# RWKV tiles of a two-layer trunk: another split of the next tile's preparation on VectorE, and another place for its token shift on TensorE

### What does this kernel compute?

```python
def token_shift(z, mu):
    zp = jnp.pad(z, ((0, 0), (1, 1), (0, 0)))
    return z + mu * (0.5 * (zp[:, :-2] + zp[:, 2:]) - z)

def rwkv_prepare(z, p):
    z = token_shift(z, p['rwkv_mu'])
    r, k, v, w_f, w_b, a_f, a_b, g_in = _split(z, RWKV_SPLITS)   # 3 x 256, then low-rank columns
    g = jax.nn.sigmoid(g_in) @ p['rwkv_g2']
    kk = heads(k * p['rwkv_k_k'])
    kk = kk / jnp.maximum(jnp.sqrt(jnp.sum(kk * kk, -1, keepdims=True)), 1e-12)
    for d, (w_lo, a_lo) in enumerate(((w_f, a_f), (w_b, a_b))):
        log_w = -jax.nn.softplus(-(p['rwkv_w0'][d] + jnp.tanh(w_lo) @ p['rwkv_w2'][d])) - 0.5
        decay = jnp.exp(-jnp.exp(log_w))
        a = jax.nn.sigmoid(p['rwkv_a0'][d] + a_lo @ p['rwkv_a2'][d])
        k_d = k * (1 + (a - 1) * p['rwkv_k_a'])                  # the keys
        dirs.append((heads(decay), kk * heads(a), heads(k_d)))
    ...
def rwkv_readout(y, prep, p):
    ...
    bonus = sum(jnp.sum(r * k_d * r_k, -1, keepdims=True) for _, _, k_d in dirs) * v
    return (yn + bonus).reshape(B, L, RWKV_WIDTH).astype(g.dtype) * g

# wkv_scan, both directions: S = S * w - (S kk) b + v k;  y = S r
```

### What does the change do?

On TensorE, the first segment of the next tile's preparation (the token shift, line 992; for the last tile the turn of a mix tile) moves from between the two level-1 products to between `mats(0)` and `mats(1)` of d = 1. On VectorE the last addition of the token shift is split: the low-rank columns come first and release ScalarE, the other 768 columns (512 in the narrow tiles) are added one segment later, behind the level-2 addition. The keys and the bonus (lines 2027 to 2033) move from the segment behind level 5 to the one behind level 4. The shift's semaphore then counts two per tile, and those who wait for it count so too.

```diff
-                sp.wait_ge(rs["zs_ready"], NT * (l + 1))
+                sp.wait_ge(rs["zs_ready"], 2 * NT * (l + 1))
...
                         mats(0)
                         if d == 1:
+                            next(ahead, None)
                             pe.wait_ge(R["mats_used"], used + 1)
...
-                            if lv == 1 and d == 0:
-                                next(ahead, None)
...
                 def low_rank(i):
-                    act.wait_ge(R["zs_ready"], seen(R["zs_ready"]))
+                    act.wait_ge(R["zs_ready"], seen(R["zs_ready"], 2) - 1)
...
                     part = (b - a) // 2
-                    V.tensor_tensor(zs[:, a:a + part], pb[:, 6, 0:part], rb["mu"][:, a:a + part], ALU.mult)
-                    step(V.tensor_tensor(zs[:, a + part:b], pb[:, 7, 0:part], rb["mu"][:, a + part:b], ALU.mult))
-                    V.tensor_tensor(zs[:, a:b], zs[:, a:b], zr[:, i, a:b], ALU.add).then_inc(R["zs_ready"], 1)
-                    dve.wait_ge(R["zs_ready"], sent(R["zs_ready"]))
+                    ranks_at = 3 * RW
+                    V.tensor_tensor(zs[:, a + part:b], pb[:, 7, 0:part], rb["mu"][:, a + part:b], ALU.mult)
+                    step(V.tensor_tensor(zs[:, a:a + part], pb[:, 6, 0:part], rb["mu"][:, a:a + part], ALU.mult))
+                    V.tensor_tensor(zs[:, ranks_at:b], zs[:, ranks_at:b], zr[:, i, ranks_at:b], ALU.add).then_inc(R["zs_ready"], 1)
                     yield
+                    V.tensor_tensor(zs[:, a:ranks_at], zs[:, a:ranks_at], zr[:, i, a:ranks_at], ALU.add).then_inc(R["zs_ready"], 1)
+                    dve.wait_ge(R["zs_ready"], sent(R["zs_ready"], 2))
...
                     V.tensor_tensor(arr[:, 2], xwa[:, 1], over_dirs(kk), ALU.mult)
-                    yield
+                    if i == 0:
+                        yield
                     step(V.scalar_tensor_tensor(arr[:, 3], xwa[:, 1], -1.0, over_dirs(rb["k_a"]), ALU.add, ALU.mult))
...
                         V.tensor_tensor(heads(rb["bonus"][:, i, :]), heads(v_), over_heads(st[:, RH:2 * RH]), ALU.mult)
-                    if i == 0:
-                        yield
+                    yield
                     dve.wait_ge(R["cum_sum"], seen(R["cum_sum"]))
```

### What did one profiled run look like?

One profiled execution on the slowest core, in us unless ns is written; L12 is line 12 of the kernel. 1 busy time (PEld: TensorE's weight loads), 2 busy tenths in 40 slices (PEclk: granted clock), 3 DMA queues, 4 the chain that ended last, 5 costly groups with the idle time before them and its releaser, 6 DMA issues.

```text
span 2220.2 us, 40816 instructions
## 1 busy us (share of the span) xinstructions
PE 1839.5 (83%) x15763; PEld 1069.9 (48%) x15763; DVE 728.9 (33%) x1613; ACT 359.6 (16%) x818; POOL 399.1 (18%) x601
## 2 busy tenths in 40 slices
PE   5998898888979989887885788888679988888882
PEld 3444476664535444444442355676444444444441
DVE  4102266655551111111112834675551111111114
ACT  0001442220111111110100014332111101110110
POOL 0000001210022322222231000111022322233221
PEclk9999999999999999999998899999779999999996
DMA  9885000003078999999996830100359999999994
GB/s 376 321 339 174 0 33 18 12 3 148 29 314 345 417 416 413 408 406 404 409 411 242 325 97 1 49 3 13 129 223 369 415 414 414 413 406 407 398 387 164
DMA packets 135619, 569.72 MB, mean 257 GB/s; under 512 B 24160, under 2 KB 34512, under 8 KB 101568
## 3 DMA queue, kind: packets, MB, share of 16 engines
q1 hardware_dynamic: 113472, 530.03, 60.2%
q0 software_dynamic: 22016, 37.83, 4.6%
HBM read 562.41 MB, written 40.98 MB: 272 GB/s over the span
## 4 chain that ended last, share of the span: by engine, by line
PE 43%; DMA 22%; SPq 16%; DVE 12%; issue 4%; ACT 3%; POOL 0%; POOLq 0%; DVEq 0%; ACTq 0%
DMA arena<-in_exp_w_up_dram 17%; SPq L760 9%; PE pb L925 7%; SPq L763 6%; PE pb L1433 5%; PE pb L1430 4%; PE pb L1111 3%; DMA arena<-in_ada_w_dram 2%; PE pb L1450 2%; PE pb L867 2%; PE pb L1181 1%; PE pb L956 1%; PE pb L1038 1%; PE pb L959 1%; PE pb L992 1%
## 5 line engine op out<-in xcount | busy, mean ns | idle before, releaser
L1433 PE MATMUL pb<-arena 128*64 128x256 f32 x3712 | 460.7, 402 | 116.0 <-DMA arena<-in_exp_w_up_dram 115.2
L1433 PEld LDWEIGHTS pb<-arena 128*64 128x64 f32 x3712 | 294.2, 143 | 254.1 <-issue 139.3
L2384 DVE TENSOR_TENSOR arena<-arena,pb 128x128 f32<-128x128 f32 (+1 forms) x128 | 38.7, 302 | 672.3 <-ACT arena L1802 672.3
L1450 PE MATMUL pb<-arena 128*64 128x512 f32 x928 | 224.7, 604 | 1.6 <-DVE arena L2390 1.6
L925 PE MATMUL pb<-arena 128*128 128x464 f32 (+3 forms) x480 | 185.4, 544 | 3.4 <-ACT arena L1523 3.4
L1802 ACT ACTIVATE arena<-pb 128x128 f32<-128x128 f32 (+1 forms) x128 | 37.1, 290 | 898.3 <-PE pb L1433 770.2
L2374 DVE COPY arena<-pb 128x512 f32<-128x512 f32 x116 | 80.4, 693 | 214.0 <-PE pb L1450 214.0
L2488 POOL DMA_INDIRECT arena<-h_rows,arena x116 | 121.3, 1046 | 98.7 <-POOL arena L2481 98.7
L2513 POOL DMA_INDIRECT y_rows<-arena x116 | 118.9, 1025 | 107.9 <-POOL arena L2506 99.0
L925 PEld LDWEIGHTS pb<-arena 128*128 128x128 f32 x480 | 91.3, 193 | 90.8 <-issue 80.0
L2506 POOL COPY arena<-arena 128x1 uint32 x128 | 23.2, 181 | 543.5 <-DVE arena L2374 454.6
(11 more groups left out here) (299 smaller groups left out, 2422.9 us busy)
## 6 DMA issues: line engine op xcount, KB each, us to landing
arena<-in_exp_w_gate_dram SPq DMA_DIRECT2D x128, 1024.0 KB, 16.0
arena<-in_exp_w_up_dram SPq DMA_DIRECT2D x128, 1024.0 KB, 25.2
arena<-in_exp_w_down_dram SPq DMA_DIRECT2D x128, 1024.0 KB, 25.0
arena<-in_ada_w_dram SPq DMA_DIRECT2D x40, 1024.0 KB, 7.9
arena<-y_rows SPq DMA_DIRECT2D x36, 512.0 KB, 6.5
arena<-mod_rows SPq DMA_DIRECT2D x17, 512.0 KB, 7.4
arena<-in_ada_w_dram SPq DMA_DIRECT2D x4, 2048.0 KB, 17.0
arena<-in_w_in_dram SPq DMA_DIRECT2D x4, 1920.0 KB, 16.7
```

Source lines behind the costliest of these rows:

```text
L1433: last = mm(pb[f * FEW:(f + 1) * FEW, 2 + j % 2, 0:FF], gT_few[j % 2][:, k, :], slot[:, :, k, f * P:(f + 1) * P], start=(k == 0), stop=(k ...
L1450: last = mm(pb[c * FEW:(c + 1) * FEW, 5, :], aT_few[j % 2][:, k, :], w, start=(k == 0), stop=(k == 1))
```

### What were the times without the change?

| what | value |
|---|---|
| time, median of 3 runs | 2229.15 us (2227.84 to 2230.07) |
| profiled execution, its own time | 2222.07 us |
| its span | 2220.2 us |
| TensorE (matmul) busy | 1839.5 us, 83% |
| VectorE busy | 728.9 us, 33% |
| ScalarE busy | 359.6 us, 16% |
| DMA, mean over the span | 257 GB/s |

### What happened to the run time?

Run time went down by 0.97%.

The kernel after took 2204.62 us (median of 4 runs, 2202.37 to 2209.95), the kernel before, run beside it, 2228.49 us (2227.83 to 2230.07). The ratio is 0.9903 with a 95% interval of 0.9884 to 0.9921: by this ratio 21.6 us less, between 17.6 and 25.9.

A forecast was written before the change was run, and what follows sets the result against it. No engine is full in the RWKV tiles; a chain hopping between TensorE, VectorE and ScalarE sets the end. Gains of 18.4 + 6.6 = 25 us, less 4 us for new waits, gave 2208 us, range 2201 to 2217.

The forecast's parts named there:

- Keys and bonus: Moved behind level 4, about 3.2 us fits VectorE's 3.35 us idle; TensorE's wait for arrays goes, about 2.4 us a tile.
- Token shift: TensorE's 3.42 us shift, put where it idles up to 1.5 us, lets VectorE's level-1 copy come some 1.4 us earlier.
- Low-rank columns first: On VectorE's chain, 192 columns take about 0.3 us, not 1.17 for 960; the rest falls behind level 2: 0.8 us.
- The narrow tiles: Preparation of the two narrow tiles: by fewer columns, an estimated 3.3 us won for each, 6.6 us together.
- The 4 us taken off for new waits: Taken off the 25 us sum for waits that appear behind the ones removed.
- the 4.6 us forecast: Gain for each of four full tiles prepared, three in layer 0 and one in layer 1; 18.4 us in all.
- 6.6 us forecast: Gain for the two narrow tiles together, an estimated 3.3 us each.
- The stages behind: Stages after the RWKV tiles start as much earlier, since the chain runs through these tiles.

### Why was the prediction right in its total, and which of its steps missed?

**The main cause of the outcome.** The change takes 21.6 us (17.6 to 25.9) off 2228.49, and the largest part is that VectorE no longer computes the next tile's keys and bonus while TensorE waits for that tile's arrays, which it has to turn. That move alone, without the other two, made the kernel 15.2 us faster (9.6 to 20.7), with every full tile of layer 0 at 38.05 us instead of 40.54. The whole change brings full tiles without a stretch at the lower clock to 36.1 to 36.4 us. 2208 us in a range of 2201 to 2217 was forecast, 2204.62 measured.

**Keys and bonus: 2.4 us a full tile, right.** The forecast took 3.2 us of work into 3.35 us of idle time ahead of level 5, and bounded the gain by TensorE's wait for the arrays, not by the work moved. In the trace the work ends 0.18 us before the addition starts, that addition isn't late, TensorE's wait of 2.4 us a tile is gone, and the tile won 2.43 us there; 2.49 with this part alone. What bounds the gain now is TensorE itself: its products end at 410.89 us and the turning of the arrays starts at 410.89.

**Token shift: 1.4 us forecast, 1.06 measured.** The shift, 3.42 us of TensorE's time, was to go where TensorE idles up to 1.5 us anyway, push the second matrices of d = 1 back and let VectorE's level-1 copy come 1.4 us earlier. It did: the copy starts 6.8 us after the tile's first mask, 8.21 before. But the copies of both directions now stand back to back, so TensorE's correction of d = 0, which used to be made while VectorE idled, comes only after them, and VectorE waits 0.57 us for it before the level-1 additions. At the token shift on VectorE 1.06 us is left.

**Low-rank columns first: 0.8 us forecast, right.** The addition on the chain went from 1.17 to 0.37 us, and ScalarE, which waits for it, starts 1.66 us after the token shift begins, 2.45 before: 0.79 us won. The room behind level 2 was there, as VectorE still waits 1.93 us for TensorE ahead of the level-3 addition. The rest, put there, costs 0.16 us by another way: GpSimd, which waits for VectorE, starts its products 5.13 us after the level-2 addition, 3.93 before, and a product of VectorE that now overlaps it by 0.32 us takes 0.59 us instead of 0.43.

**The narrow tiles: 3.3 us each forecast, 0.85 and 1.46 measured.** This step failed. It scaled the full tile's gain down by the number of columns, but a narrow tile's preparation has no bonus, and only one of the two was late. While the first narrow tile is prepared, TensorE works on a full one and reaches the arrays just as they come: before, its products ended at 1488.94 us and the turning started at 1489.05, so there was next to nothing to win; keys and bonus moved alone won 0.27 us there. While the second is prepared, TensorE did wait 2.05 us, and 1.51 us of that is left, since the arrays now hang on ScalarE. The chain after shows it:

```profile
1508.26 0.61 ACT arena L1687
1508.87 0.52 ACT arena L1610
1509.41 0.70 DVE arena L2047
1510.25 0.85 PE pb L1027 x6
```

ScalarE's last exponential (L1610) stands behind its copies of the products that follow level 5 (L1687), and moving the keys doesn't make those copies earlier.

**The 4 us taken off for new waits** came out right by luck. Some waits did grow, but the full tiles without a stretch at the lower clock won 4.2 to 4.45 of the 4.6 us forecast, and the four full tiles together 17.2 of 18.4. What the 4 us covered was the excess of the narrow tiles (6.6 us forecast, 2.3 measured). Two errors of about one size cancelled, and the total of 21 us came out near the 19.5 us that the traces show in the two RWKV stages.

**The stages behind, forecast to start as much earlier: not shown.** From the first mask of the last tile of layer 0 to the first mask of layer 1 the profiled execution after took 961.07 us and the one before 952.67, though the last tile itself takes 38.2 us in both; six kernels differ there by up to 9 us. So the two profiled executions differ by 16.7 us, not by 19.5, and how the timed 21.6 us splits between the RWKV tiles and the rest is not known.

**What the sum left out: TensorE's clock.** The forecast added three gains as if each stood for itself. The token shift alone gained nothing that can be measured (ratio 0.9989, 0.997 to 1.0009), nor did the low-rank order alone (1.0005, 0.9985 to 1.0025), though the trace of each shows its direct gain of about 1.1 and 0.8 us a tile. In the one profiled execution of each, every full tile of layer 0 has a stretch at 1.2 GHz (granted clock 0.96 over the tile), which costs about 1.5 us: with the shift alone four low-rank matmuls take 3.45 us instead of 1.98, with the low-rank order alone the eight transposes of the arrays take 1.97 us instead of 1.02. With keys and bonus moved alone the clock is 1.00 in all three tiles. In the whole change two of the three are at 1.00, and the first, with such a stretch, took 37.75 us instead of 36.4.

That the small parts pay only where the large one is there is not shown: the two together without it took 8.5 us less (4.5 to 12.5), and with it they add about 6.4 us (21.6 less 15.2). The profile of the two together doesn't show where its gain lies: every full tile has a stretch at the lower clock, and layer 0 took 123.54 us, 123.04 before.

What brings a stretch about stays open. Each stretch at the arrays in layer 0 begins within 1 us of the end of a wait of 2.4 us for them, but of twelve such waits, in the kernel before and the three kernels that keep keys and bonus behind level 5, five had no stretch behind them. And the stretches at the low-rank product need no such wait: with the shift alone the first one is at 1.2 GHz from 361 us on, while the first 2.42 us wait ends at 382.05, and the whole change, with no such wait in layer 0, has one too. The longest wait of TensorE ahead of these two in their tiles was 1.5 and 0.8 us.

The Trainium skill, page "TensorE: Matmul & The Clock Gate", section "HAM oscillation — how this bites in real kernels", tells of a kernel whose groups of matmuls are parted by waits for DMA, and which falls back to half clock in every round of its loop. The traces agree in the picture, with a stretch at half clock (granted clock 0.50 at its lowest) in all nine full tiles of layer 0 of the three kernels that keep keys and bonus behind level 5 and move one or both of the other parts, but not in the cause: no wait of TensorE in these tiles is longer than 2.42 us, and some stretches have only waits of 0.8 us ahead of them in their tile.

### What carries over to other kernels?

Bound what a move can win by the wait that it ends on the engine behind it, not by the work moved: here 3.2 us of work moved won 2.4 us, because TensorE's wait was 2.4. Ask it anew for each kind of tile; where the other engine arrives just in time, the same move won 0.27 us. And look at the granted clock of each round before adding up small gains: a stretch at the lower clock cost 1.5 us here, more than either of the small gains.

### What did the runs show of the hardware that was not expected?

Small edits moved the stretches at the lower TensorE clock: one of three tiles had one before, all three with either small part alone, none with keys and bonus alone (layer 0, one profiled execution of each).

VectorE's product of two tiles in SBUF, 256 columns, took 0.78 us instead of 0.43 in a narrow tile after the change. It used to start after the second of two 512-column products of GpSimd had ended (at 1476.93 us, the product on VectorE at 1477.18), and now starts inside it (GpSimd until 1466.56 us, VectorE from 1466.06):

```profile
1464.04 2.52 POOL L2454 TENSOR_TENSOR arena<-arena 128x512 f32<-128x512 f32 x2
```

```profile
1466.06 0.78 DVE L2015 TENSOR_TENSOR arena<-arena 128x256 f32<-128x256 f32 x1
```

The Trainium skill, page "SBUF — State Buffer", section "Who interferes with whom", says that a VectorE instruction with two inputs in SBUF contends with a GpSimd instruction that reads SBUF. The trace agrees: the overlap of 0.50 us goes with 0.35 us more.
